# DeltaNet's chunk work between the tiles of its input product, with an inverse on diagonal blocks of 64

### What is the reference?

```python
proj = u @ w_in                                   # 1024 -> 4112: q, k, v, z, beta, a
qkv = silu(causal_depthwise_conv(proj[..., :3072], conv_w))    # width 4
q, k = l2norm(q) * 128 ** -0.5, l2norm(k)
beta, g = sigmoid(beta_logit), -exp(a_log) * softplus(a + dt_bias)
gc = cumsum(g)                                    # within a chunk
decay = exp(where(i >= j, gc[i] - gc[j], -inf))
m = eye + where(i > j, (k * beta) @ k.T * decay, 0)
u, w = solve(m, v * beta), solve(m, k * beta * exp(gc))        # unit lower triangular
for each chunk:
    v_new = u - w @ state
    o = (q * exp(gc)) @ state + ((q @ k.T) * decay) @ v_new
    state = state * exp(gc[-1]) + (k * exp(gc[-1] - gc)).T @ v_new
y = (rmsnorm(o) * silu(z)) @ w_out
```

### What does the change do?

The chunk work has no stage of its own any more. Each half of each of the 33 tiles of dn_in can carry steps: a table (dn_places) says which step of which chunk stands at (tile, half). Half 0 is TensorE's place after 4 of a tile's 8 blocks of rows (mm_block calls between), half 1 the place behind the tile. All engines go through the same table in their own order: VectorE and ScalarE have half 0 behind the split of the slab for tile m + 2 and half 1 behind the tile's evacuation. A step with a number waits for the step before it on the other engines.

The columns of w_in are reordered to k, v, q, z behind the gates' tile. Row sums, root and spread are separate for k and q. The order of the steps: gates at tiles 1 to 4, decay at 5 to 7, k's norm at 10 to 12, k by k at 12 and 13, the transposed start at 14 and 15, the levels from (14, 1) to (20, 1), states from (21, 0) to (24, 1), q's norm at 26 to 28, q by k and outputs from (28, 1) to (30, 1).

The inverse: each chunk of 128 is two diagonal blocks of 64, one on partitions 0 to 63 and one on 64 to 127, in tiles 64 columns wide. Each product of a level s = 2 to 32 is 16 matmuls of 64x64 on 64 columns (8 heads, 2 blocks) into one bank, with one copy or subtraction of 512 elements per partition, or 256, for all heads. The last level, s = 64, is made from the block below the diagonal (AX) with 8 matmuls for each of two products. Two transposes per chunk go (st and at); one of 16 small matmuls comes (turned). The product with w goes: the right-hand side v plus key by state is formed first (rest) and then solved (solve). The state and q have their sign turned for that.

dn_in's share for GpSimd goes from 4 to 0, so VectorE makes its low parts, and its lag goes from 4 to 0. The masks shrink to 64 columns, so the constants loaded at the start are 1263 columns instead of 1967. The joins on "dn_in", "dn_a", "dn_b" and "dn_c" go; one on "dn_end" stands behind the whole.

```diff
-GEMMS = [("dn_in", 0, "dn_w_in", 1024, 4224, 2, 4), ("dn_out", 0, "dn_w_out", 1024, 1024, 1, 0)]
+GEMMS = [("dn_in", 0, "dn_w_in", 1024, 4224, 1, 0), ("dn_out", 0, "dn_w_out", 1024, 1024, 1, 0)]
...
+                    between()
                 for key in ready(k):
...
+        def dn_places():
+            at_ = {}
+
+            def put(m, half, *step):
+                at_.setdefault((m, half), []).append(step)
+
+            for n in range(4):
+                put(1 + n, 1, "gate%d" % n)
+            for n, c in enumerate((1, 2, 0)):
+                put(5 + n, 1, "decay", c)
+            for j in range(8):
+                put(3 + j, 1, "row", "k", j)
+                put(19 + j, 1, "row", "q", j)
+            put(10, 1, "root", "k")
+            put(26, 1, "root", "q")
+            for m, half, j0 in ((11, 1, 0), (12, 0, 4)):
+                put(m, half, "spread", "k", j0)
+            put(12, 1, "kk", 1)
+            put(13, 0, "kk", 2)
+            put(13, 1, "kk", 0)
+            put(14, 0, "turned", 1)
+            put(14, 1, "turned", 2)
+            put(15, 0, "turned", 0)
+
+            def levels_(c, first):
+                slot = first
+                for s in (2, 4, 8, 16, 32, 64):
+                    if s < CHS[c][1]:
+                        for step in ("left", "merge"):
+                            put(slot // 2, slot % 2, step, c, s)
+                            slot += 1
+
+            levels_(1, 29)
+            levels_(2, 30)
+            levels_(0, 31)
+            put(15, 1, "keys", 1)
+            put(16, 0, "keys", 2)
+            put(16, 1, "keys", 0)
+            put(20, 1, "gated", 1)
+            put(21, 0, "gated", 2)
+            for c, slot in ((0, 42), (1, 45), (2, 48)):
+                for step in ("rest", "solve", "state"):
+                    if step != "state" or c < 2:
+                        put(slot // 2, slot % 2, step, c)
+                    slot += 1
+            for m, half, j0 in ((27, 1, 0), (28, 0, 4)):
+                put(m, half, "spread", "q", j0)
+            for n in range(3):
+                put((57 + n) // 2, (57 + n) % 2, "qk", n)
+                put((59 + n) // 2, (59 + n) % 2, "outs", n)
+            return at_
...
+        def pe_deltanet(e, L):
+            so_far(e, "dn_start", L)
+            g = "dn_in", L
+            for m in range(33):
+                mm_block(e, g, m, G[g].first + m, lambda k: UH[:, upos(k, False)], lambda k: UL[:, upos(k, False)],
+                         lambda k: [("uh", L, 0, k), ("ul", L, 0, k)], between=lambda: dn_steps(e, L, m, 0, pe_dn))
+                if m == 0:
+                    mm_norm(e, ("n", L, 0), T1)
+                dn_steps(e, L, m, 1, pe_dn)
+            so_far(e, "dn_end", L)
+            for h in range(8):
...
+        def pe_dn(e, L, what, *a):
+            def unit(*name):
+                key = ("ch", L, *name)
+                banks.take(key)
+                e.wait_ge(*freed(*key))
+                return key
...
+            elif what == "kk":
+                key = unit(c, "kk")
+                o = compact(L, c, "kk")
+                e.wait_ge(*at("xn", L, 15))
+                for h in range(8):
+                    for b in blks:
+                        last_ = e.matmul(o[b, h, 0:H], K(h)[:, b], K(h)[:, b], start=True, stop=True)
+                last_.then_inc(*up("pe_small", key))
...
+            elif what == "left":
+                s = a[1]
+                key = unit(c, ("t", s))
+                o = compact(L, c, ("t", s))
+                e.wait_ge(*at("off", L, c, s))
+                e.wait_ge(*at("dd", L, c, s))
+                for h in range(8):
+                    if s == 64:
+                        last_ = e.matmul(o[64:128, h, :], B["AX"][0:64, h, :], B["DD"][0:64, h, :], start=True, stop=True)
+                    for b in blks if s < 64 else ():
+                        last_ = e.matmul(o[b, h, 0:H], B["OFF"][b, h, 0:H], B["DD"][b, h, 0:H], start=True, stop=True)
+                last_.then_inc(*up("pe_small", key))
+            elif what == "merge":
+                s = a[1]
+                e.wait_ge(*at("tm", L, c, s))
+                if 2 * s < C and s < 64:
+                    key = unit(c, ("m1", s))
+                    o = compact(L, c, ("m1", s))
+                    for h in range(8):
+                        for b in blks:
+                            last_ = e.matmul(o[b, h, 0:H], B["DT"][b, h, 0:H], B["T"][b, h, 0:H], start=True, stop=True)
+                    last_.then_inc(*up("pe_small", key))
+                key = unit(c, ("m2", s))
+                o = compact(L, c, ("m2", s))
+                for h in range(8):
+                    if s == 64:
+                        last_ = e.matmul(o[0:64, h, :], B["T"][64:128, h, :], B["DT"][64:128, h, :], start=True, stop=True)
+                    for b in blks if s < 64 else ():
+                        last_ = e.matmul(o[b, h, 0:H], B["T"][b, h, 0:H], B["DT"][b, h, 0:H], start=True, stop=True)
...
+            elif what == "solve":
+                for n in range(2):
+                    key = unit(c, "vn", n)
+                    e.wait_ge(*at("dt", L, c, "all"))
+                    if C > H:
+                        e.wait_ge(*at("dxl", L, c))
+                    e.wait_ge(*at("rc", L, c, n))
+                    for i in range(4):
+                        h = 4 * n + i
+                        o = ps(*key)[:, 128 * i:128 * i + 128]
+                        last_ = e.matmul(o[0:H], B["DT"][0:H, h, 0:H], DN_R[0:H, h, :], start=True, stop=True)
+                        if C > H:
+                            last_ = e.matmul(o[64:128], B["DX"][:, h, :], DN_R[:, h, :], start=True, stop=True)
...
+        def act_deltanet(e, L):
+            so_far(e, "dn_start", L)
+            join(e, "dn_start", L)
+            for m in range(34):
+                if m < 33:
+                    split_high(e, G["dn_in", L].first + m + 2)
+                    dn_steps(e, L, m, 0, act_dn)
+                if m >= 2:
+                    x = dn_tile(m - 1)
+                    e.wait_ge(*at("cv", L, x))
+                    e.activation(DX[:, x, :], DX[:, x, :], ACT.Silu).then_inc(*up("act_step", ("xs", L, x)))
+                    if x < 16:
+                        act_square(e, ("l2" + "qk"[x // 8], L), x % 8, DX[:, x, :], ("xs", L, x))
+                if m == 0:
+                    act_sqrt(e, ("n", L, 0), (7, 0), 128, T1, 1.0 / 1024, *(("free", "tile", ("w1", 2), 31) if L == 3 else ()))
+                elif m < 25:
+                    x = dn_tile(m)
+                    e.wait_ge(*at("cin", L, x))
+                    e.activation(DX[:, x, :], CV[:, m % 2, 3:3 + T1], ACT.Copy, scale=par("dn_conv", (L // 3) * 96 + 72 + x)).then_inc(*up("act_step", ("cmul", L, x)))
+                if m < 33:
+                    dn_steps(e, L, m, 1, act_dn)
...
+            if what == "decay":
+                if c > 0:
+                    for n in range(2):
+                        e.wait_ge(*at("ch", L, c, "gb", n))
+                        e.activation(B["EB"][:, HS[n], 0:C], halves(L, c, "gb")[n][:, :, 0:C], ACT.Exp).then_inc(*up("act_step", ("eb", L, c, n)))
+                kd = SMC[0:C, c, 1, :]
+                e.wait_ge(*at("kdd", L, c))
+                e.activation(kd, kd, ACT.Exp).then_inc(*up("act_step", ("kde", L, c)))
+                e.wait_ge(*at("dmin", L, c))
+                e.activation(B["AQ"][0:C, :, 0:C], B["AQ"][0:C, :, 0:C], ACT.Exp).then_inc(*up("act_step", ("dexp", L, c)))
+            elif what == "turned":
+                e.wait_ge(*at("ch", L, c, "dd"))
...
+        def dve_deltanet(e, L):
+            so_far(e, "dn_start", L)
+            slot = L // 3
+            join(e, "dn_start", L)
+            e.memset(CV[:, :, 0:3], 0.0).then_inc(*up("dve_step"))
+            e.wait_ge(*last("dve_step"))
...
+                    e.tensor_tensor(BA, ps("tile", g, 0)[0:16, 0:T1], r_main()[0:16, :], ALU.mult).then_inc(*up("dve_step", ("ba", L), ("free", "tile", g, 0)))
+                elif m < 25:
+                    x = dn_tile(m)
+                    dve_conv(e, g, L, m, m % 2, x, DX[:, x, :], lambda j: par("dn_conv", slot * 96 + j * 24 + x))
+                else:
+                    x = dn_tile(m)
+                    e.wait_ge(*at("tile", g, m))
...
+            if what == "decay":
+                e.wait_ge(*at("ch", L, c, "gc"))
+                e.tensor_copy(gcc, ps("ch", L, c, "gc")[0:C, 0:8]).then_inc(*up("dve_step", ("gcc", L, c), free("gc")))
+                e.wait_ge(*at("gcc", L, c))
+                for n in range(2):
+                    o = halves(L, c, "gb")[n]
+                    e.wait_ge(*at("ch", L, c, "gb", n))
+                    if c > 0:
+                        e.wait_ge(*at("eb", L, c, n))
+                    e.tensor_tensor(D[0:C, HS[n], 0:C], o[0:C, :, 0:C], bc(gcc[:, HS[n]], C), ALU.subtract).then_inc(*up("dve_step", ("dsub", L, c, n)))
```

(65 more changed lines are left out.)

758 lines of the change are left out of this document (293 added, 465 removed).

### Where does the old version spend its time?

How to read it: one execution, slowest core, us unless ns; L and a number is a source line. 1 busy time by engine, 2 the same in 40 slices (tenths; PEclk the granted TensorE clock), 3 DMA queues, 4 the chain that set the end, 5 groups by cost and what they waited for, 6 DMA issues and landing times.

```text
span 3136.6 us, 49625 instructions
## 1 busy us (share of the span) xinstructions
PE 2860.6 (91%) x20170; PEld 2626.1 (84%) x20170; DVE 1863.0 (59%) x2543; ACT 1315.7 (42%) x2171; POOL 820.0 (26%) x544
## 2 busy tenths in 40 slices
PE   6887999999998899988799979999898899999798
PEld 5777899977998899877789968888675799899798
DVE  6754588666766855775456452222555577676644
ACT  5521454345545664452146442222442344443443
POOL 4532253102522252453225321110000121121321
PEclk9988999978999899998899989999896799999899
DMA  4300277623763466430037623323220388676454
GB/s 152 114 28 1 82 235 242 204 67 108 222 215 128 152 218 222 133 116 28 1 103 240 222 81 94 94 90 96 86 88 1 101 295 296 228 269 229 128 180 136
DMA packets 127809, 449.05 MB, mean 143 GB/s; under 512 B 13880, under 2 KB 19040, under 8 KB 127584
## 3 DMA queue, kind: packets, MB, share of 16 engines
q1 hardware_dynamic: 127584, 445.89, 43.9%
HBM read 444.77 MB, written 1.06 MB: 142 GB/s over the span
## 4 chain that ended last, share of the span: by engine, by line
PE 47%; DVE 5%; ACT 1%; issue 1%; POOL 0%; DMA 0%; SPq 0%; DVEq 0%; POOLq 0%; ACTq 0%
PE PS L644 13%; PE PS L646 13%; PE PS L645 13%; PE PS L815 1%; PE PS L690 1%; PE PS L821 1%; DVE RBUF L1222 1%; PE PS L826 1%; PE PS L1091 1%; PE PS L1089 1%; PE PS L1053 0%; PE PS L1066 0%; POOL RBUF L2345 0%; DVE TMP L2082 0%; DVE UL L1279 0%
## 5 line engine op out<-in xcount | busy, mean ns | idle before, releaser
L644 PE MATMUL PS<-UH,WH 128*128 128x272 f32 (+2 forms) x3752 | 1147.0, 306 | 82.7 <-ACT UH L1196 15.8
L646 PE MATMUL PS<-UH,WL 128*128 128x272 f32 (+2 forms) x3752 | 1132.3, 302 | 0.0
L645 PE MATMUL PS<-UL,WH 128*128 128x272 f32 (+2 forms) x3752 | 1129.9, 301 | 0.0
L471 DVE TENSOR_TENSOR WL<-WR,WH 128x1024 fp32r<-128x1024 f32 (+1 forms) x556 | 677.7, 1219 | 641.6 <-ACT WH L465 636.1
L465 ACT ACTIVATE WH<-WR 128x1024 fp32r<-128x1024 f32 (+1 forms) x693 | 724.9, 1047 | 794.5 <-PE PS L646 785.6
L644 PEld LDWEIGHTS PS<-UH,WH 128*128 128x128 f32 x3752 | 718.5, 191 | 145.4 <-issue 75.3
L645 PEld LDWEIGHTS PS<-UL,WH 128*128 128x128 f32 x3752 | 721.9, 192 | 20.1
L646 PEld LDWEIGHTS PS<-UH,WL 128*128 128x128 f32 x3752 | 720.4, 192 | 19.2
L646 PE MATMUL PS<-HR,WL 128*128 128x272 f32 (+2 forms) x1728 | 512.8, 297 | 0.0
L644 PE MATMUL PS<-HR,WH 128*128 128x272 f32 (+2 forms) x1728 | 512.1, 296 | 0.0
L645 PE MATMUL PS<-HR,WH 128*128 128x272 f32 (+2 forms) x1728 | 510.1, 295 | 0.0
(11 more groups left out here) (363 smaller groups left out, 2659.2 us busy)
## 6 DMA issues: line engine op xcount, KB each, us to landing
WR<-in_mlp_w SPq DMA_DIRECT2D x256, 512.0 KB, 4.3
WR<-in_ffn_wi SPq DMA_DIRECT2D x176, 512.0 KB, 4.1
SCR<-in_w_mod SPq DMA_DIRECT2D x144, 512.0 KB, 4.6
WR<-in_dn_w_in SPq DMA_DIRECT2D x66, 512.0 KB, 3.6
WR<-in_ffn_wo SPq DMA_DIRECT2D x64, 512.0 KB, 4.2
WR<-in_da_w_in SPq DMA_DIRECT2D x24, 512.0 KB, 3.6
WR<-in_ffn_wo SPq DMA_DIRECT2D x32, 384.0 KB, 3.4
WR<-in_w_in SPq DMA_DIRECT2D x19, 512.0 KB, 3.6
```

What stands on the lines that cost most here:

```text
L471: e.tensor_tensor(lo, weight_raw(u), hi.bitcast(F32), ALU.subtract) \
L644: e.matmul(o, hi[:, k - k0, :], h, start=k == 0, stop=False)
L645: e.matmul(o, hi[:, k - k0, :], l, start=False, stop=False)
L646: last = e.matmul(o, lo[:, k - k0, :], h, start=False, stop=k == p.K // 128 - 1)
```

### How long did it take before?

| | |
|---|---|
| time, median of 3 runs | 3142.67 us (3140.56 to 3144.27) |
| the profiled execution | 3138.52 us, span 3136.6 us |
| TensorE, VectorE, ScalarE, GpSimd busy | 91%, 59%, 42%, 26% of the span |
| mean granted clock of TensorE | 0.934 of 2.4 GHz |
| chunk work, first layer | 170.9 to 340.7 us |
| chunk work, second DeltaNet layer | 1425.2 to 1593.3 us (168.1 us) |

### What happened to the run time?

Run time went down by 4.5%.

The changed kernel takes 2999.57 us (median of 4 runs, 2992.91 to 3003.86), the kernel before, beside it, 3141.61 (3138.93 to 3144.27). The ratio is 0.9546, 95% interval 0.9525 to 0.9567: 142 us less. The forecast was 2990, its range 2935 to 3080. The profiled execution took 2992.91 us, with a span of 2990.8 and a mean granted clock of 0.941.

The account below looks back on a forecast made before the run. VectorE, held up by GpSimd, was taken to bound the convolution tiles. Two stretches, 88 + 149 = 237 us instead of 313, save 152 over both passes, constants 1: 3138.5 - 152 - 1 = 2985.5, forecast 2990, range 2935 to 3080.

Parts of the forecast that it names:

- the stage: DeltaNet stage of a pass, norm's reciprocal to output norm's first row sum: 237 us instead of 313.
- the second stretch: From tile 15's second half to the stage's end, with TensorE the later engine: 148.8 us per pass.
- part 4: Chunk work in TensorE's queue between product tiles: TensorE sets the pace, VectorE covered by only 1 us; 148.8 us per pass.
- Part 1: Convolution tiles: weights' low part moves from GpSimd to VectorE, so a tile takes 3.74 us against 4.60.
- Part 2: Table switches and small steps between early tiles, on ScalarE and VectorE: their chain covers TensorE and takes 88 us.
- B: Level slots: TensorE's clock at its low level, 45 us more per pass, 3080, or half of it, 3035; chance 0.16.
- D: Slower than before: low clock through all of the later, TensorE-paced stretch, 122 us more per pass, 3234; chance 0.05.
- Part 3: Inverse in blocks of 64: a unit of 32 narrow records takes about 0.95 us instead of 1.78.
- Rival E: Inverse: the 64-wide blocks don't overlap on the array, 1.8 us a unit, 50 us more, 3040; chance 0.05.
- Rival C: Level slots: the steps' waits add up, 1 us more at each of 30 slots, 60 us, 3050; chance 0.13.
- A: First stretch: TensorE is the bound from the first tile, 28 us earlier in each pass, 2934; chance 0.12.
- F: ScalarE's table loads: each switch also costs a drain, 20.5 us per pass, 3031; chance 0.01.

Follow-up runs that it names:

- e1: The kernel before with one edit: dn_in's low parts made by VectorE instead of GpSimd; 3109.1 us.
- e7: The changed kernel with 16 further, unused products of 128 columns in front of the first key spread, filling TensorE's wait for the keys' reciprocal; 2986.2 us.
- e5: The changed kernel with the 64-column products issued block by block (8 heads upper, then 8 lower) instead of upper and lower in turn per head; 3032.3 us.
- e2: The changed kernel with dn_in's low parts put back on GpSimd (share 4); 3027.7 us.
- e3: The changed kernel with every chunk step from decays to outputs behind tile 32, same order; gates, row sums, roots and spreads stay; 3003.6 us.
- e6: e3 with the inverse's levels done one chunk after the other (1, 2, 0) instead of the three chunks in turn; 3046.0 us.

### Why the prediction came out right, and where its working was off

**The sum.** Forecast for the stage: 237 us; measured 240.5 and 235.8. With 3138.5 - 147.8 - 1 the sum would be 2989.7, and the profiled execution took 2992.9. The median lies 6.7 above that one and 9.6 above the forecast. Some of the closeness is luck: one pass lies above the 237 and one below, and the sum of the second stretch is closer than its parts (part 4).

**Part 1, the split.** Forecast: 3.74 us a tile for 4.60, 24 tiles, 21 us per pass. e1 shows 17.4 and 13.6 per pass in the stage, 33 us in all. The tile itself came out at 3.66 us in the changed kernel and 3.76 in e1. In e1's first pass the 23 distances between convolution tiles are 19.1 us shorter together, and the first tile comes 1.1 us later; why the second pass gains only 13.6 is open. The prediction also misread in a detail: of a tile's three taps one is held up (0.50, 0.50 and 2.58 us in the tile at 62.39), not two, and it takes 2.1 us more, not 2.4. The sum used only the 3.65 and is not touched.

**Part 2, the chain on ScalarE and VectorE.** Convolutions came 9.04, 8.79 and 6.28 us apart at the decays (forecast 9.1, 9.1, 6.2), 16 tables were loaded as forecast, and no drain behind a load showed. The stretch took 91.8 us for 88 forecast. Where I had TensorE covered with some 60 us of work, it is busy for 77 of 91.8, in part because it ran at the low clock behind the 3.91 us wait. The prediction weighed the clock for the levels (rivals B and D), where it never fell, and not for the spreads, where it did. e7 gets 4.7 us of the first pass back.

**Part 3, blocks of 64.** Forecast 0.95 us a unit, measured 0.94 to 0.98. That the blocks overlap was taken from a row in which they did so in part; e5 shows that they do because upper and lower block stand in turn, and prices it at 33 us. Rival E, no overlap, did not happen; it put the price of that at 50.

**Part 4, where it stands.** The second stretch was to be 148.8 us and is 148.7: product tiles 17.5 x 3.0 = 52.5 (421 records in it at 0.125 make 52.6), waits 5 (idle time measured: 4.2). The levels' tiles came 12.3, 12.0, 10.3 and 9.3 us apart for 10.3 forecast, so four tiles took 43.9 us for 41.2; what made up for the 2.7 was not looked into. Rival C, 1 us of wait at each of 30 slots, did not happen: the longest wait is 1.2. That VectorE's cover is thin was right, though: e2, with a slower VectorE, is 9.9 us longer in this stretch.
What the prediction left open, and what I had wrong when e3 was written, is what the place between the tiles does. It is worth 4 us of 142 by the medians, 10.5 by the traces, and 17 once the low clock at the spreads is gone (e7 against e3). No rival of the prediction asked for it. I had put the missing waits down to the product's matmuls; e3 and e6 show that in the levels the other two chunks' units do the hiding, with no product near.

**Rivals.** A (2934) fell: the chain of part 2 sets the pace of the first stretch. B and D fell, with a clock of 1.00 in the levels. F fell by the loads' rows.

**So where do the 142 us come from?** 28 to 33 are the split (e1, e2). The place is 4 to 10 (e3). The rest, some 100 to 110, is the chunk work itself: 33 for pairing the blocks (e5) and 42 for the turns of three chunks (e6, measured without the product; the kernel before had two chunks side by side, so this is their worth against none, not against before). What is left of TensorE's 29 us per pass beyond the pairing's 19, narrower products and fewer of them, was not taken apart. Nor were the 24 us of waits that go in each pass: the joins between the chunks, the two waits of 8.4 and 9.9 us for VectorE and the third chunk's turn all went at once, and no run parts them.

### What carries over to other kernels?

Work moved between the tiles of another product gains only the waits that it still had. First see whether the work's own independent parts, taken in turn, leave any: a version with the steps behind the product tells it in one run. When small matrices stand on different quarters of the array, issue them in turn, quarter by quarter (measured here for two of the four). And look at the granted clock behind each wait of TensorE of 2 to 5 us where TensorE is behind: a few products without use in the wait can be worth more than a shorter chain, but only there. Look in more than one trace, since the same wait lowered the clock in one pass and not in the other.

### What did the runs show of the hardware that was not expected?

The same 32 records of 64x64 on 64 columns take 0.94 to 0.98 us with the two blocks in turn and 1.51 one after the other. Long rows of them, with product matmuls between or without, kept the clock: 1.00 from 118.9 to 267.6 in the changed kernel, 0.95 from 182 to 222 in e3, where it had come up from 0.50 in such work.
Two waits of about 4 us in the same kernel did not cost the same: behind one (L2066, for the gates) more speed brought nothing, behind the other (L678) it brought 13 us in the median, 5 of them in the two traced stages.
